# Cache rows moved in quarters, one per q tile, beside an attention stage

**Profile.** How to read it: one execution, slowest core, us unless ns; L and a number is a source line. 1 busy time by engine, 2 the same in 40 slices (tenths; PEclk the granted TensorE clock), 3 DMA queues, 4 the chain that set the end, 5 groups by cost and what they waited for, 6 DMA issues and landing times. The chain is left out here.

```text
span 1417.3 us, 28779 instructions
## 1 busy us (share of the span) xinstructions
PE 1310.4 (92%) x11781; PEld 1234.3 (87%) x11781; DVE 680.2 (48%) x1116; ACT 483.8 (34%) x833; POOL 483.6 (34%) x292
## 2 busy tenths in 40 slices
PE   4999879989989999999999998799998999798997
PEld 4988879989889999999999997699977788688785
DVE  5887678868702121212111002672147777576532
ACT  4332332235432222222222222333354455353531
POOL 2222210000034444444443433043356666565400
PEclk9999999999999999999999999899999999899999
DMA  8577884457533333333333334135355776575601
GB/s 197 93 136 117 145 136 134 134 205 266 193 84 105 97 104 99 111 101 104 96 104 97 90 89 105 45 89 157 101 168 178 226 253 210 194 266 152 238 16 46
DMA packets 248038, 194.21 MB, mean 137 GB/s; under 512 B 44752, under 2 KB 232040, under 8 KB 247184
## 3 DMA queue, kind: packets, MB, share of 16 engines
q1 hardware_dynamic: 247152, 159.48, 42.3%
q10 hardware_dynamic: 800, 33.53, 6.6%
HBM read 172.60 MB, written 53.87 MB: 160 GB/s over the span
## 5 line engine op out<-in xcount | busy, mean ns | idle before, releaser
L109 POOL TENSOR_TENSOR w_lo<-raw,w_hi 128x1024 fp32r<-128x1024 f32 x145 | 348.2, 2402 | 720.7 <-ACT w_hi L104 469.9
L167 PE MATMUL acc<-act_hi,w_hi 128*128 128x256 f32 x1728 | 351.9, 285 | 6.0 <-PEq L444 3.3
L167 PE MATMUL acc<-act_lo,w_hi 128*128 128x256 f32 x1728 | 350.0, 284 | 0.0
L167 PE MATMUL acc<-act_hi,w_lo 128*128 128x256 f32 x1728 | 349.6, 284 | 0.0
L167 PEld LDWEIGHTS acc<-act_hi,w_hi 128*128 128x128 f32 x1728 | 269.8, 190 | 8.3 <-issue 5.2
L167 PEld LDWEIGHTS acc<-act_lo,w_hi 128*128 128x128 f32 x1728 | 269.8, 189 | 0.0
L167 PEld LDWEIGHTS acc<-act_hi,w_lo 128*128 128x128 f32 x1728 | 269.7, 189 | 0.0
L104 ACT ACTIVATE w_hi<-raw 128x1024 fp32r<-128x1024 f32 x149 | 157.5, 1057 | 293.2 <-PE acc L167 250.7
L1399 DVE SCALAR_TENSOR_TENSOR sig<-acc,vec,sig 128x520 f32<-128x520 f32 x16 | 12.2, 759 | 289.3 <-PE acc L167 289.3
L2060 PE MATMUL acc<-act_hi,w_hi 128*128 128x256 f32 (+1 forms) x512 | 112.7, 302 | 11.1 <-ACTq L2380 10.6
L2060 PE MATMUL acc<-act_hi,w_lo 128*128 128x256 f32 (+1 forms) x512 | 105.4, 288 | 0.0
(11 more groups left out here) (324 smaller groups left out, 1936.7 us busy)
## 6 DMA issues: line engine op xcount, KB each, us to landing
raw<-a_w_glu SPq DMA_DIRECT2D x64, 512.0 KB, 4.1
s_kv<-cache_kv ACTq DMA_DIRECT2D x8, 4088.0 KB, 15.7
raw<-a_w_in SPq DMA_DIRECT2D x32, 512.0 KB, 4.3
raw<-b_w_in SPq DMA_DIRECT2D x32, 512.0 KB, 4.2
q_spread<-scratch_q SPq DMA_DIRECT2D x16, 768.0 KB, 6.9
raw<-a_w_out SPq DMA_DIRECT2D x16, 512.0 KB, 4.0
raw<-w_kv SPq DMA_DIRECT2D x16, 512.0 KB, 4.0
k_rows<-cache_kv SPq DMA_DIRECT2D x32, 256.0 KB, 7.1
```

The source lines that it names most:

```text
L109: pool.tensor_tensor(self.mem.wl[s][:, :, :], self.mem.raw[s][:, :, :], self.mem.wh[s][:, :, :].bitcast(F32), ALU.subtract).then_inc(self. ...
L167: ins = nc.tensor.matmul(mem.acc[a][:, 256 + lo:256 + hi], w[s][:, k, :], x[:, k0 + k, lo:hi], start=first and k == 0 and i == 0, stop=las ...
```

**Starting point.**

| what | value |
|---|---|
| time, median of 3 runs | 1420.58 us (1419.46 to 1425.35) |
| profiled execution, its span | 1419.1 us, 1417.3 us |
| TensorE busy | 1310.4 us (92%) |
| VectorE, ScalarE, GpSimd busy | 680.2, 483.8, 483.6 us |
| mean granted TensorE clock | 0.974 of full speed |
| one move of a sequence's old rows in this stage | 4088 KB, median 16.6 us from issue to landing |
| one load of a tile's weights in this stage | 512 KB, median 4.3 us |
| one spread of the decode queries | 768 KB, median 6.9 us |
| issues of the four moves | 1093.43, 1150.49, 1200.36, 1262.06 us |

**Task.**

```python
kv = rms_norm(x, kv_norm) @ w_kv                      # keys and values, prompt and decode
kv_all = concatenate([kv_past, kv], axis=1)           # decode: 512 old rows and 1 new one
kv_state = kv_all[:, 1:]                              # returned as sample_kv, 8 x 512 rows of 8 KB
proj = rms_norm(x, norm_pre) @ w_in                   # 3 groups of q, and a gate z
for g in range(3):                                    # dilations 1, 4, 16
    o, lse = attn_fn(q[:, :, g], ...)
out = x + rms_norm((softmax(lse) * o).sum() * silu(z) @ w_out, norm_post)
```

**Modification.** Each of the four moves in this stage is cut into four DMAs of 128 rows (the last of 127). They are issued at the end of q tiles 24 to 39, one each, in order of the sequences; before, a whole move was issued at the end of every fifth of these tiles. The final wait counts 20 DMAs in place of 8. The rows moved, and all other instructions, stay as they are.

```diff
-    copy_at = {Q0 + 8 + 5 * i: NS // 2 + i for i in range(NS // 2)}
+    pieces = 4
+    copy_at = {Q0 + 8 + i: (NS // 2 + i // pieces, i % pieces) for i in range(NS // 2 * pieces)}
...
-            sp.wait_ge(mem.cache_moved, 16 * NS)
+            sp.wait_ge(mem.cache_moved, 16 * (NS // 2 + NS // 2 * pieces))
...
                 if t in copy_at:
-                    s = copy_at[t]
-                    act.dma_start(ten["s_kv"][s, 0:SEQ - 1, :, :, :],
-                                  ten["cache_kv"][s, 1:SEQ, :, :, :]).then_inc(mem.cache_moved, 16)
+                    s, part = copy_at[t]
+                    lo, hi = part * SEQ // pieces, min((part + 1) * SEQ // pieces, SEQ - 1)
+                    act.dma_start(ten["s_kv"][s, lo:hi, :, :, :],
+                                  ten["cache_kv"][s, lo + 1:hi + 1, :, :, :]).then_inc(mem.cache_moved, 16)
```

**Effect.** Run time went down by 0.64%.

The change made the kernel faster by 0.64%: 1412.56 us (1411.34 to 1416.90, 5 runs) against 1421.99 us before (5 runs), ratio 0.9936, 95% interval 0.9917 to 0.9955, that is 9.1 us of 1421.99. The five times stand in two groups, three at 1411.3 to 1412.6 and two at 1416.5 to 1416.9 us; the profiled execution is of the slower group (1416.51 us, span 1414.7 us).

What follows compares the result with a forecast made beforehand. From the eighth q tile on, TensorE was taken to bound the kernel. The terms 7.5 + 1.5 - 1 = 8 us, taken from 1420.6 us, gave 1412.6 us, between 1406 and 1419.

Steps and rivals of the forecast that it cites:

- the third move costs the sixth spread about 8.7 us: Decode-query spread behind the 4 MB move issued at 1200.36 us: lands after 15.15 us against 6.46, about 8.7 us lost.
- 7.5 us of stall: TensorE's one long wait for GpSimd's scaled scores, 8.2 us: 7.5 us of it were to be taken back.
- 1.5 us of clock: The 18 matmuls behind the stall, 3.90 us at a lower clock against 2.41 elsewhere: another 1.5 us gained.
- a quarter takes 4 us: A 1 MB quarter, estimated from a whole move's 16.6 us, is done before a spread issued 6.5 us later starts.
- all sixteen cost 1 us: Quarters near every spread from the third to the seventh: 1 us charged in all.
- the other three moves cost little: Spreads near the other three whole moves were said to show only waits of 2 to 4 us.
- the waits near them stay: Waits of 2 to 4 us at spreads near the other three moves were left in place, with no gain counted.
- the sum, 8 us: Whole kernel: 7.5 us of wait plus 1.5 of clock less 1 for quarters gives 8 us gained.

**Why the prediction was right in its sum, and where it was not.**

The main cause of the gain is one collision that the change takes away. Before, the third of the four moves, 4 MB from HBM to HBM, was issued 6.5 us ahead of the sixth spread of the decode queries (`q_spread`). The spread then took 15.15 us to land, VectorE stood 8.3 us for it, TensorE 8.2 us behind that, and the next tile ran at a mean clock of 0.78. With quarters, in the profiled execution, the sixth spread was on time and its two tiles took 19.00 us in place of 28.40: 9.4 us. With that one move alone in quarters the kernel took 0.9931 of the time before, on another chip. With that one move whole and the other three in quarters the 8.2 us were back and the ratio was 0.9967, against 0.9914 for the whole change on the same chip. The size of the pieces is not what it takes: four whole moves, issued just behind the spreads, came to 0.9917.

Step by step:

- That the third move costs the sixth spread about 8.7 us, and that its split gives back 7.5 us of stall and 1.5 us of clock, was right: 9.0 us forecast, 9.4 us measured.
- That a quarter takes 4 us and is done before a spread issued 6.5 us behind it starts, so that all sixteen cost 1 us, was wrong. A quarter took 7.3 us from issue to landing (median of sixteen; 5.2 to 10.5), so its end reached into the spread. The 16.6 us of a whole move had been scaled by bytes; why a quarter takes longer than its share was not tested. In the first trace of the change the fourth and fifth spread landed after 7.83 and 7.97 us, and each cost 3.3 us, 6.6 us in all; the quarters ahead of them had landed 0.8 and 1.4 us behind the spread's issue, those ahead of the sixth and seventh, which were on time, 0.3 and 0.5 us. In a second trace one of these spreads was late, the sixth. Over all traces, 13 of the fourth to seventh spreads had a quarter issued 6.5 us ahead: VectorE waited for 8 of them, 0.17 to 1.20 us, and 3 were late enough to cost time. Another 13 had no move in the tile ahead, and it waited for none. With no quarter in the tile ahead of any spread the kernel came to 0.9880.
- That the other three moves cost little and the waits near them stay was wrong for the last. A wait of 3.8 us at the eighth spread had been caused by the fourth move: beside it the issue of the key loads ahead of that spread took 7.98 us, and the spread's own issue then waited 1.4 us for the store of the queries to land. In quarters this went, 4.1 us with the clock; with the fourth move left whole and only the third in quarters it stayed, at 3.8 us.
- So the sum, 8 us, came out near the 9.1 us measured partly by luck: a cost set 2 to 6 us too low was offset by a gain of 4.1 us that was not counted.

Such a small delay costs so much because it has a threshold. Where the third to the seventh spread kept VectorE waiting 0.17 to 0.70 us, the q tile around it took the usual 9.2 us; where it kept it waiting 0.76 us or more, the tile took 10.9 us or more, in all seven traces. What goes with it is in the timeline of the kernel after, at the late fifth spread:

```profile
1190.82 1.24 POOL L1896 TENSOR_SCALAR scores<-scores,prob_scale 128x384 f32<-128x384 f32 x1
1191.29 0.69 DVE L2215 TENSOR_TENSOR d_products<-k_rows,q_spread 128x512 f32<-128x512 f32 x1 [1.12 <-DMA q_spread<-scratch_q]
...
1192.03 2.39 POOL L109 TENSOR_TENSOR w_lo<-raw,w_hi 128x1024 fp32r<-128x1024 f32 x1
1192.62 2.35 DVE L2215 TENSOR_TENSOR d_products<-k_rows,q_spread 128x512 f32<-128x512 f32 x1
...
1199.31 0.55 PE L1965 MATMUL aux<-ident,scores 128*128 128x128 f32 x3 [2.62 <-POOL scores L1896]
```

and in that of the kernel before, at its fifth spread, which came in time:

```profile
1184.02 0.91 DVE L2214 TENSOR_TENSOR d_products<-k_rows,q_spread 128x512 f32<-128x512 f32 x1
...
1185.02 2.40 POOL L109 TENSOR_TENSOR w_lo<-raw,w_hi 128x1024 fp32r<-128x1024 f32 x1
```

The second product takes 0.91 us when it starts ahead of GpSimd's weight split and 2.35 us when it starts 0.59 us behind its start; it then ends 0.55 us after the split does (1194.97 against 1194.42). VectorE's wait of 1.12 us and the 1.44 us by which the product is longer make up the 2.6 us that TensorE then waits, and with the lower clock (mean 0.85 in the tile behind) the loss comes to 3.3 us. The Trainium skill, page "SBUF — State Buffer", section "SBUF: two separate sides", says that VectorE and GpSimd share one pair of ports as an exclusive lock: a VectorE operation with two SBUF inputs needs it beside a GpSimd operation that reads SBUF, and whichever starts first keeps it for its whole instruction; by that rule the trace agrees at the split, 2.35 us against 0.91. It does not at the first two rows above: the first product started 0.47 us behind GpSimd's scaling of scores, which took 1.24 us, and still took only 0.69 us. No run here took the split away, so that the lock is what makes the threshold is argued and not shown.

**To carry to other kernels.**

Before a bulk copy is cut up, look for the short transfer with no slack that it meets, and ask whether issuing it just behind that transfer does the same; here whole moves placed so gained as much as sixteen pieces, and pieces placed so gained most. Here the copy spread evenly over the stage came near every one of the short transfers and delayed some of them a little. Do not scale a transfer's time by its bytes when others are in flight, and read for each short transfer how many tenths of a microsecond it may be late before the next engine's order turns against it.

**What was not expected of the hardware.**

The move in flight slowed another queue's transfers and held even their issue. Beside a whole move the spread's two issues, 1.00 us otherwise, took 7.04 us. The move landed 16.8 us behind its issue at 1200.36 us, and the spread only 4.8 us after that, though it had been issued 10.3 us before; without a move a spread takes about 6 us in all. DMA of the kernel before from 1040 to 1320 us, by queue (packets, MB, share of 16 engines' time):

```profile
q1 hardware_dynamic: 49880, 43.03, 49.1%
q10 hardware_dynamic: 320, 16.74, 16.4%
```

The queue of the moves, q10, takes 16.4% of 16 x 280 us for 320 packets, 2.30 us of an engine each; a packet of the other queue takes 0.044 us. If a transfer of small packets takes turns with such large ones, it waits long for each turn. The Trainium skill, page "DMA: Bandwidth & Descriptors", section "Queues, rings and completion order", says that an engine goes round its queues packet by packet; the 15.15 us of the spread beside the move, against 6 to 7 us without, fit that, but no run here varied the packets' size alone. In quarters the same queue had 512 packets and 15.6% of that time, 1.37 us each, still some 30 times a packet of the other queue; so a quarter in flight can hinder a spread too, less and for a shorter time.
